# Projections of tiles 0 to 2 first, those of tile 3 in three parts, in a hybrid mLSTM and HGRN2 layer

## The edit

The unit order is p12 of tiles 0, 1 and 2 in full, then for each tile p3, output projection, four units of p12 of tile 3 and the sample tile (for tiles 0 to 2), and ff. Since their stages lie far apart now, the normed activations of tiles 1 to 3 go to DRAM (`hS`) and come back (`hload`). The one queue of generators becomes two, `a` and `n`, from which `pull` takes in turn; the rate is 1.0 throughout. The norms behind p3 and the final norms are pulled as pieces of lane `n`, some generators have extra `yield`s, and the last tile's final norm takes its sums of squares 512 columns at a time. The pages by which token-major matmuls and the norm's writes are ordered are those of one block of 128 tokens, where they were those of all 512. `p12` uses two or three staging buffers by argument, and other scratch places.

```diff
+        if T["kind"] == "p" and t > 0:
+            T["hS"] = dr("hS", (128, 16, 512), BF16)
...
-        T["hT"] = b_xt.v(16384, BF16, 16, 512) if t == 0 else (b_ht.v(0, BF16, 16, 512) if p else hTs)
+        T["hT"] = (b_ht.v(0, BF16, 16, 512), b_xt.v(16384, BF16, 16, 512), b_xt.v(0, BF16, 16, 512), b_ht.v(0, BF16, 16, 512), hTs)[t]
...
-    order = u12(0, 12) + u12(0, 10) + u3 + u4 + u12(10, 12) + uf
-    for t in (1, 2):
-        order += u3 + u4 + u12(0, 12) + uf
-    order += u3 + u4 + uf
+    fill = [(0, 4), (4, 8), (8, 12)]
+    order = u12(0, 12) * 3
+    for t in range(4):
+        order += u3 + u4 + (u12(*fill[t]) if t < 3 else []) + uf
...
-    bg = {"gens": [], "acc": 0.0, "rate": 1.0}
-
-    def pull():
-        while bg["gens"]:
-            try:
-                next(bg["gens"][0])
-                return True
-            except StopIteration:
-                bg["gens"].pop(0)
+    lanes = {"a": [], "n": []}
+    bg = {"acc": 0.0, "rate": 1.0, "last": "n"}
+
+    def pull(only=None):
+        names = [only] if only else (["n", "a"] if bg["last"] == "a" else ["a", "n"])
+        for nm_ in names:
+            q = lanes[nm_]
+            while q:
+                try:
+                    next(q[0])
+                    bg["last"] = nm_
+                    return True
+                except StopIteration:
+                    q.pop(0)
         return False
...
+    def tb_pages(v, k0, k1, t0, m):
+        if v.step != 1024 or m != 128:
+            return v.p(k0, k1)
+        return [v.buf.pages[(v.off + kc * 1024 + t0 * 2) // PAGE] for kc in range(k0, k1)]
+
+    def dense_tm(wt, src, t0, m):
         w, r_w = wt
         bank = nbank()
-        MM([(PSF(bank, 0, 512, m), [(src[:, kc, t0:t0 + m], w(kc, 0, 512)) for kc in range(16)])], r_w + r_src, PB[bank])
+        MM([(PSF(bank, 0, 512, m), [(src[:, kc, t0:t0 + m], w(kc, 0, 512)) for kc in range(16)])], r_w + tb_pages(src, 0, 16, t0, m), PB[bank])
...
-               PB[bank] + par.p(), dst.p(half * 8, half * 8 + 8))
+               PB[bank] + par.p(), tb_pages(dst, half * 8, half * 8 + 8, t0, LB))
...
-    def norm1(T, xviews, xnviews):
+    def norm1(T, xviews, xnviews, blocks=None):
...
-            yield from norm_block(xv[0:LB, :], xv.p(), LB, xnviews[b % 2], b, PO_GMIX, T["hT"], b * LB)
+            dst, t0 = (T["hT"], b * LB) if blocks is None else (blocks[b % 2], 0)
+            yield from norm_block(xv[0:LB, :], xv.p(), LB, xnviews[b % len(xnviews)], b, PO_GMIX, dst, t0)
+            if blocks is not None:
+                S.dma("sp", f"hs{b % 2}", T["hS"][:, :, b * LB:(b + 1) * LB], dst[:], dst.p(), DR("H", T["id"], b))
             if b + n < nb:
                 load(b + n)
-
-    def p12(ctxs, lo, hi, cvbuf, cvoff, pre=None):
+                yield
+        if T["kind"] == "p" and blocks is None and T["id"] > 0:
+            S.dma("sp", "hs0", T["hS"].rearrange("p a b -> p (a b)"), T["hT"][:].rearrange("p a b -> p (a b)"), T["hT"].p(),
+                  sum((DR("H", T["id"], b) for b in range(4)), []))
+
+    def hload(t):
+        T = tiles[t]
+        T["hT"] = b_ht.v(0, BF16, 16, 512)
+        S.dma("sp", "hld", T["hT"][:].rearrange("p a b -> p (a b)"), T["hS"].rearrange("p a b -> p (a b)"),
+              sum((DR("H", t, b) for b in range(4)), []), T["hT"].p())
...
             ACT(aref[:, 2, :], aref[:, 1, :], AF.Exp, aref.p(), aref.p())
             TT(kx[:], k_[:], w_[:], ALU.mult, k_.p() + w_.p(), kx.p())
             yield
+            if T.get("sp"):
+                yield
...
-    def p3(ctxs):
+    def p3(ctxs, hook):
         for i, (kind, u) in enumerate((("OM", 0), ("OM", 1), ("GH", 0), ("GH", 1))):
             (wt,) = ws_take([U_OM + i])
+            hook(i)
...
+        if junk is not None:
+            k4 = b if c["T"]["kind"] == "p" else 4
+            ACT(junk[0:LB, 0:512], xa, AF.Square, px, junk.p() + ssq4.p(), accum_out=ssq4[0:LB, k4, nb:nb + 1])
...
-    def norm2(c, b, xnoff):
+    def norm2(c, b):
         LB = c["LB"]
-        xn = b_rr.v(xnoff + (b % 2) * 4096, BF16, 2048)
+        xn = b_aa.v(8192 + (b % 2) * 4096, BF16, 2048)
...
+                    if c["T"]["kind"] == "s" and part == 0 and i == 0:
+                        drain("n")
...
-    def final_norm(c, b, gf, junk):
+            tm_units(ctxs, list(range(base + 4, base + 8)), "aT", part == NPART - 1, done, junk if part == NPART - 1 else None)
+
+    def final_norm(c, b, gf, junk, chunk=False):
         LB, sc = c["LB"], (4 + b if c["T"]["kind"] == "p" else 13)
+        k4 = b if c["T"]["kind"] == "p" else 4
         xbp, r_x, r_s = c["x"][0:LB, b, :], c["x"].p(b), ssq.p()
         sq = ssq[0:LB, sc:sc + 1]
-        ACT(junk[0:LB, :], xbp, AF.Square, r_x, junk.p() + r_s, accum_out=sq)
+        while lanes["a"] and not chunk:
+            yield
+        if chunk:
+            S.op("dve", lambda: dve_e.tensor_reduce(out=sq, in_=ssq4[0:LB, k4, :], axis=mybir.AxisListType.X, op=ALU.add), ssq4.p(), r_s)
+        else:
+            ACT(junk[0:LB, :], xbp, AF.Square, r_x, junk.p() + r_s, accum_out=sq)
         ACT(sq, sq, AF.Ln, r_s + eps_t.p(), r_s, scale=1.0 / D, bias=eps_t[0:LB, :])
         ACT(sq, sq, AF.Exp, r_s, r_s, scale=-0.5)
-        STT(xbp, xbp, sq, gf[0:LB, :], ALU.mult, ALU.mult, r_x + r_s + gf.p(), r_x)
-        S.dma("sp", f"y{c['T']['kind']}{b}", c["dst"][b * LB:(b + 1) * LB, :], xbp, r_x, ())
+        yield
+        n = 2 if chunk else 1
+        w = 2048 // n
+        for i in range(n):
+            cs = slice(i * w, (i + 1) * w)
+            r_xi = c["x"].buf.v(c["x"].off + b * 8192 + i * w * 4, F32, w).p()
+            STT(xbp[:, cs], xbp[:, cs], sq, gf[0:LB, cs], ALU.mult, ALU.mult, r_xi + r_s + gf.p(), r_xi)
+            S.dma("sp", f"y{c['T']['kind']}{b}{i}", c["dst"][b * LB:(b + 1) * LB, cs], xbp[:, cs], r_xi, ())
+        yield
...
-        bg["gens"].append(init_states())
+        lanes["a"].append(init_states())
+        lanes["n"].append(norm1(tiles[1], [b_rr.v(0, F32, 2048), b_rr.v(8192, F32, 2048)], [b_rr.v(16384, BF16, 2048), b_rr.v(20480, BF16, 2048)]))
...
-    x1v = [b_xt.v(0, F32, 2048)]
-    xn1v = [b_xt.v(8192, BF16, 2048), b_xt.v(12288, BF16, 2048)]
+        lanes["a"].append(rec_p(T))
+
+    for T in tiles + [TS_]:
+        T["rm_ready"] = lambda: None
+    for t in (1, 2):
+        tiles[t]["sp"] = True
     tiles[0]["rm_ready"] = lambda: start_rec(tiles[0])
-    bg["rate"] = 1.0
-    p12([tiles[0]], 0, 12, b_uh, 0, pre0)
+    p12([tiles[0]], 0, 12, b_uh, 0, 3, pre0)
     tiles[0]["rh_ok"] = True
-    n11 = norm1(tiles[1], x1v, xn1v)
-    for _ in n11:
-        pull()
-    tiles[1]["rm_ready"] = lambda: None
-    bg["rate"] = 1.5
-    p12([tiles[1]], 0, 10, b_uh, 0)
+    drain("n")
+    lanes["n"].append(norm1(tiles[2], [b_hg.v(8192, F32, 2048)], [b_uh.v(12288, BF16, 2048)]))
+    p12([tiles[1]], 0, 12, b_uh, 0, 3)
+    drain("n")
+    p12([tiles[2]], 0, 12, b_uh, 0, 3)
     drain()
+    gfv, junkv = b_rr.v(8192, F32, 2048), b_rr.v(16384, BF16, 2048)
+
+    def load_gf(v):
+        S.dma("sp", "gf", v[:], gfin_d.partition_broadcast(128), (), v.p())
+
+    def gf_gen():
+        load_gf(gfv)
+        yield
+
     for t in range(4):
         T = tiles[t]
         ctxs = [ctx_of(T)] + ([ctx_of(TS_)] if t == 3 else [])
         c0 = ctxs[0]
-        bg["rate"] = 1.0
-        if t == 0:
-            for b in range(2):
-                xload(c0, b)
-        else:
-            for c in ctxs:
-                for b in range(c["NB"]):
-                    xload(c, b)
-        p3(ctxs)
-        if t == 0:
-            for b in range(2, 4):
-                xload(c0, b)
-        if t + 1 < 4 and t >= 1:
-            xv = [b_rr.v(0, F32, 2048), b_rr.v(8192, F32, 2048)]
-            xnv = [b_rr.v(16384, BF16, 2048), b_rr.v(20480, BF16, 2048)]
-            bg["gens"].append(norm1(tiles[t + 1], xv, xnv))
-            if t + 1 == 3:
-                bg["gens"].append(norm1(TS_, xv, xnv))
-        xnoff = 12544 if t < 3 else 0
-
-        def p4_done(c, b):
-            bg["gens"].append(norm2(c, b, xnoff))
-        tm_units(ctxs, u4, "uT", True, p4_done)
-        if t == 0:
-            tiles[1]["rm_ready"] = lambda: None
-            p12([tiles[1]], 10, 12, b_rr, 0)
-        elif t < 3:
-            nT = [tiles[t + 1]] + ([TS_] if t + 1 == 3 else [])
-            for n_ in nT:
-                n_["rm_ready"] = lambda: None
-            drain_norm1 = [g for g in bg["gens"]]
-            while len(bg["gens"]) > 4:
-                pull()
-            p12(nT, 0, 12, b_rr, 0)
+
+        def hook(i):
+            if i in (2, 4, 7, 10):
+                if i == 2:
+                    drain("n")
+                xload(c0, (2, 4, 7, 10).index(i))
+            if i == 5 and t == 3:
+                xload(ctxs[1], 0)
+            if i == 0 and t == 0:
+                bl = [b_rr.v(20480, BF16, 16, 128), b_rr.v(24576, BF16, 16, 128)]
+                lanes["a"].append(norm1(tiles[3], [b_rr.v(8192, F32, 2048)], [b_rr.v(16384, BF16, 2048)], bl))
```

(104 more changed lines are left out.)

19 lines of the change are left out of this document (9 added, 10 removed).

## What the kernel has to compute

```python
h = rmsnorm(x, g_mix)                                # x: 2048 prompt tokens and 64 decode tokens a core, width 2048
qk_pre, v_m, o_m, if_pre, f_h, i_h, q_h, g_h, gate_a, gate_b = split(h @ w_in)
q_m, k_m = split(silu(causal_conv(qk_pre, w_conv)))
hm = mlstm_chunkwise(q_m, k_m, v_m, if_pre)          # carries C, n, m from block to block
oh = hgrn2_chunkwise(q_h, 1 - f, i_h, log f)         # carries S; f from f_h
y_a = (rmsnorm(hm) * sigmoid(o_m)) @ w_branch_a
y_b = (rmsnorm(oh) * silu(g_h)) @ w_branch_b
x = x + (sigmoid(gate_a) * y_a + sigmoid(gate_b) * y_b) @ w_out
h2 = rmsnorm(x, g_ffn)
x = x + square(relu(h2 @ w_ff1)) @ w_ff2
y = rmsnorm(x, g_final)
```

## Baseline

| what | value |
|---|---|
| time, median of 3 runs (range) | 4607.22 us (4587.4 to 4852.44) |
| the profiled execution: its own time; span of its slowest core | 4598.44 us; 4596.9 us |
| spans of the 8 cores | 4559.4 to 4596.9 us |
| PE busy | 4078.4 us (89%), 22402 matmuls |
| DVE busy; ACT busy | 1388.3 us (30%); 1285.0 us (28%) |
| chain that ended last | PE 75%, DMA 9%, DVE 6%, ACT 6%, issue 3% |

### Profiler output for the unedited kernel

How to read it: one execution, slowest core, us unless ns; L and a number is a source line. 1 busy time by engine, 2 the same in 40 slices (tenths; PEclk the granted TensorE clock), 3 DMA queues, 4 the chain that set the end, 5 groups by cost and what they waited for, 6 DMA issues and landing times.

```text
span 4596.9 us, 59879 instructions; the slowest of 8 cores (4559.4 to 4596.9 us)
## 1 busy us (share of the span) xinstructions
PE 4078.4 (89%) x22402; PEld 1959.7 (43%) x22402; DVE 1388.3 (30%) x2509; ACT 1285.0 (28%) x2492; POOL 276.2 (6%) x517
## 2 busy tenths in 40 slices
PE   6846589969999898989999898788998899999999
PEld 3323244434444344434444343334444445444444
DVE  3334531213531213403531213421453232210112
ACT  2334531133431211323431211323343321132112
POOL 0000000000000000000000000000000000000000
PEclk9868799989999999989999999889999999999999
DMA  8765479867887997977887997557787797666775
GB/s 167 151 133 100 87 131 161 150 127 148 156 146 139 205 161 151 172 149 147 153 152 135 204 160 155 114 115 142 148 163 148 152 203 140 112 122 128 128 128 115
DMA packets 132789, 666.12 MB, mean 145 GB/s; under 512 B 16048, under 2 KB 46264, under 8 KB 59480
## 3 DMA queue, kind: packets, MB, share of 16 engines
q0 software_dynamic: 73872, 536.94, 67.5%
q1 hardware_dynamic: 58632, 125.35, 8.2%
HBM read 1146.69 MB, written 52.45 MB: 261 GB/s over the span
## 4 chain that ended last, share of the span: by engine, by line
PE 75%; DMA 9%; DVE 6%; ACT 6%; issue 3%; SPq 0%; DVEq 0%; ACTq 0%; POOL 0%; POOLq 0%
PE psb L292 74%; DMA wslot<-wu 4%; ACT rr L261 3%; PE psb L300 1%; DMA rr<-gS 1%; DMA rr<-qS 1%; DMA xt<-xp 1%; ACT L261 1%; DVE rr L270 1%; DVE rr L278 1%; DVE rr L274 1%; DVE uh L278 1%; DMA fS<-aa 1%; DMA rr<-xp 1%; ACT uh L261 0%
## 5 line engine op out<-in xcount | busy, mean ns | idle before, releaser
L292 PE MATMUL psb<-uh,wslot 128*128 128x512 bf16 x4096 | 916.7, 383 | 8.1 <-ACT aa L261 3.9
L292 PE MATMUL psb<-wslot,aa 128*128 128x512 bf16 x4096 | 901.8, 380 | 15.1 <-ACT aa L261 14.9
L292 PE MATMUL psb<-ht,wslot 128*128 128x512 bf16 x3840 | 868.7, 388 | 42.3 <-DMA wslot<-wu 16.4
L292 PEld LDWEIGHTS psb<-uh,wslot 128*128 128x128 bf16 x4096 | 398.6, 99 | 482.6 <-issue 30.7
L292 PEld LDWEIGHTS psb<-wslot,aa 128*128 128x128 bf16 x4096 | 395.4, 98 | 487.2 <-issue 26.4
L292 PEld LDWEIGHTS psb<-ht,wslot 128*128 128x128 bf16 x3840 | 380.7, 100 | 511.2 <-issue 87.5
L270 DVE TENSOR_TENSOR xt<-psb,xt 128x512 f32<-128x512 f32 x320 | 221.1, 691 | 1075.6 <-PE psb L292 1075.6
L104 POOL DMA_DIRECT2D wslot<-wu x512 | 275.5, 543 | 4258.2 <-PE psb L292 3846.7
L261 ACT ACTIVATE rq<-psb 128x512 f32<-128x512 f32 (+1 forms) x320 | 166.6, 521 | 765.4 <-PE psb L292 755.0
L261 ACT ACTIVATE rr<-rr 128x512 f32<-128x512 f32 (+8 forms) x340 | 188.1, 556 | 383.3 <-DVE rr L270 119.7
L292 PE MATMUL psb<-xt,wslot 128*128 128x512 bf16 x1280 | 279.5, 380 | 0.0
(11 more groups left out here) (159 smaller groups left out, 2836.0 us busy)
## 6 DMA issues: line engine op xcount, KB each, us to landing
wslot<-wu POOLq DMA_DIRECT2D x512, 1024.0 KB, 13.7
xt<-xp SPq DMA_DIRECT2D x22, 1024.0 KB, 35.0
yp<-xt SPq DMA_DIRECT2D x16, 1024.0 KB, 19.3
rr<-xp SPq DMA_DIRECT2D x10, 1024.0 KB, 14.4
fS<-aa SPq DMA_DIRECT2D x16, 512.0 KB, 15.9
rr<-fS SPq DMA_DIRECT2D x16, 512.0 KB, 4.5
vS<-aa SPq DMA_DIRECT2D x8, 512.0 KB, 16.5
kS<-aa SPq DMA_DIRECT2D x8, 512.0 KB, 9.4
```

The costliest lines, as they stand in the source:

```text
L292: ins = pe_e.matmul(out, lhsT=l, rhs=r, start=(i == 0), stop=(i == n - 1))
```

## Forecast, written ahead of the run

TensorE was taken to bound the kernel, with 762 us lost to idle time and lower clock; gains of 135, 40 and 120 us, 295 us in sum, gave 4310 us, range 4220 to 4440.

## Timing with the edit

Run time went down by 3.0%.

| | before | after |
|---|---|---|
| time, median of 4 runs | 4598.5 us | 4460.46 us |
| profiled execution: own time; span of the slowest core | 4598.44; 4596.9 us | 4459.8; 4458.5 us |
| spans of the 8 cores | 4559.4 to 4596.9 us | 4406.2 to 4458.5 us |
| PE busy | 4078.4 us (89%) | 4056.9 us (91%) |
| PE idle (span less busy) | 518.5 us | 401.6 us |

The ratio of the times is 0.9702, with an interval of 0.9661 to 0.9742. Executions in which the cores of a die ran at a lower clock than the others are left out of every ratio here, not of the medians.

What follows compares the result with a forecast made beforehand.

Steps and rivals of the forecast that it cites:

- the opening: 230 to 575 us, tile 0's recurrence squeezed into ten units: 226 us lost, 60% or 135 us returning with 28 units.
- the hand-over to ff of tile 0: Gap at 920 to 1035 us after the output projection: loses 58 us, 40 us won by four units behind the norm.
- the rest: Later hand-overs, drains after p12 of tiles 2 and 3, final norms moved into lanes: a quarter of 478 us, 120 us.
- The bound: Whole kernel: TensorE bounds it, matmul work stays, and only idle TensorE time and its lower clock can come back.
- its 762 us: Whole span: estimated total loss, 518 us of idle TensorE time plus 244 us for the clock of 0.947.
- The other terms: Outside the opening: 40 us at the gap before ff of tile 0 and 120 us over later parts.
- The other side: Recurrence pieces beside p12 still make PE wait on DVE, clock near 0.8: about 4650 us; chance of slower 0.03.

## Afterwards

### Why the kernel became 138 us faster, and not 288

The forecast was 4310 us, made of 135 us won in the opening, 40 at the hand-over to ff of tile 0 and 120 in the rest. Measured are 4460 us, above its range of 4220 to 4440. That the kernel would be over 2% faster was right, with 3.0%, but only with the help of pieces that the forecast did not price: without them it is 2.0%.

**What the gain is.** The largest part that was isolated is not the order of the projections but six empty pieces in the gate part of the recurrence. Before, TensorE stood at the gates' first matmul in four waits, 82.3 us in all; after, 0.4 us are left. With those pieces taken out of the changed kernel the ratio to the kernel before went from 0.9702 to 0.9803, 46 us; the kernel before with nothing but those pieces ran at 0.9858, 65 us faster. They are 46 to 65 of the 138 us, and the forecast had no term for them. The remaining 72 to 92 us are shared by stages that the trace shows and no run isolates in full. The output projections are 42.6 us shorter in all: some 17 us of it by the block-wise page records, since with those alone put back three of the four took 5 to 6 us more, and much of the rest because the next tile's norm, with a wait of 11.3 us in tile 1's and one of 12.8 us in tile 2's, no longer stands in them. The p12 stages are 70.7 us shorter, part of it by the gate pieces. Of the 50 us that ff of tile 2 lost, little is real: with the recurrences of tile 3 and of the sample tile begun later that stage grew by 36.7 us and the kernel by 6. And p3 of tile 3 grew by 15 us.

**The bound: right.** The forecast had TensorE's dense work as the floor and idle TensorE time with its clock as all that can be won. Matmuls are 22402 in both, idle time went from 518.5 to 401.6 us, the clock from 0.947 to 0.963. But its 762 us were too many: it added the clock lost over whole stretches to the idle time in them, though a low clock takes nothing while TensorE stands (one wait of 28.1 us in the kernel after has a clock of 0.57). In 230 to 575 us it counted 226 us lost, where the stretch is only 345 - 608 x 0.215 = 214 us longer than its 608 dense matmuls, the recurrence's own matmuls included.

**The opening: wrong, and nearly all of the miss.** The step was that the opening's loss of 226 us comes from tile 0's recurrence squeezed into ten units, and that 60% of it, 135 us, returns when 28 units stand behind the gates. A slice of undisturbed dense work has 535 matmuls in 115 us, 215 ns each, so a unit of 64 takes 13.76 us; what a stage takes beyond that is its excess. (The Trainium skill, TensorE: Matmul & The Clock Gate, section "Wait — 56ns, not 53.3ns?", gives 215.7 ns for 512 columns at full clock; the trace agrees.) The excess of the opening was 606.2 - 22 x 13.76 = 303.5 us before and 750.5 - 36 x 13.76 = 255.1 us after: 48 us gained for 135. Counted for the same 36 units, p12 of tiles 0 to 2 wherever it stood, it is 830.8 - 750.5 = 80 us. And p3 of tile 0, where the norm of tile 3 now stands, went from 222.9 to 288.8 us, 66 us that the forecast did not have. Together the opening cost 18 us by the first count and gave 14 by the second, where 135 were forecast.

**Where its reading failed.** The loss before was in good part not the recurrence's. Between p12 of tile 0 and p12 of tile 1 stood the norm of tile 1, with a piece of the recurrence after each of its own and no dense group for 81.4 us, 58.4 of them idle (windows, core 1). The wait of 29.4 us, which the forecast took from the list as one on the recurrence (`sm`), is the transposition of that norm's first block, which waited for its load (chain of waits; timeline of ACT and of PE):

```profile
268.40:349.80 81.40, 23.00 (x172) 17.17 (x169) 31.18 (x60) 24.47 (x55) 1.05 (x2) 0.52 0.48 118
```

```profile
269.34 23.33 DMA xt<-xp
```

```profile
292.75 1.91 ACT L261 ACTIVATE xt<-xt 128x2048 bf16<-128x2048 f32 x1 [23.50 <-DMA xt<-xp]
298.25 1.01 PE L300 MATMUL psb<-ident_b,xt 128*128 128x128 bf16 x8 [29.38 <-DVE sm L270]
```

In the kernel after this norm stands beside p12 of tile 0, which takes 231.9 us for 317.1; the gate pieces are 22 to 30 of these 85 us (they alone, in the kernel before, took 309.1 to 286.9 us on one core; without them the changed kernel has 255 for 225), and the rest goes with the moved norm, which no run isolates.

**What the opening is held by.** Three runs bear on it. With tile 0's recurrence left out the three p12 stages took 90 us less, but TensorE's idle time in them fell only from 125 to 99 us; the rest is busy time. The same kind of recurrence in ff costs 497.4 - 32 x 13.76 = 57 us, nearly all its own matmuls, so some 33 us of the 90 are due to its standing beside projections. That is a lower bound, for without it two other waits grew to 28.9 and 19.9 us. With the norms of tiles 2 and 3 left out the kernel's span fell by 70 us; on one core followed through, 36 us of it in p12 of tile 2 and 33 us in p3 of tile 0. With only more distance between those norms and their loads, work and order kept, the kernel took 36 us less (0.9702 to 0.9623): that much of the loss is the way of a load, the first one issued behind a store on SyncE and landing after 28.18 us, with only a few dense groups in between. Before, the norms of tiles 2 and 3 stood in the output projection and p12 of the tile ahead; they were moved, and their cost with them.

**The other terms: right in sum, by luck.** Forecast were 40 and 120, 160 in all; measured are 138.4 + 17.5 = 156 us, or 124 by the second count. But the gap at 920 to 1035 us, for which the 40 stood, was read as the hand-over to ff: of its 40.4 us idle 31.8 are the wait for tile 1's gates, inside ff of tile 0, which began at 963.8 us. It was the empty pieces that took it away, and not the four units in front: with those units there and the pieces taken out it was still 28.2 us, and with the pieces alone it was gone. And the final norms, which the forecast counted among the parts that pay, gave nothing by moving into a lane: p3 of tiles 1 and 2, at whose start they now stand, took 241 and 244 us before and 242 and 240 after, with TensorE idle for 16 and 19 us before and for 16 and 14 after.

**The other side: near.** It was that pieces beside p12 go on making TensorE wait on VectorE. They did, with clocks of 0.89 and 0.91 where 0.8 was feared, and it did not outweigh the rest.

**What stays open.** How much the block-wise page records give in the whole (18 us more without them, intervals overlapping), what the moved norm of tile 1 gives by itself, and what holds TensorE for the 99 us that stay idle in the opening without tile 0's recurrence, the conv's VectorE work or the norms; no run took the conv away.

### What to carry to other kernels

Where pieces of a side task are woven into a fixed program order, count the dense groups between a load's issue and its first use on the main engine, and compare them with the load's time to landing in that stretch; an empty piece is no instruction at all, and six of them gave 65 us here. When a wait is put down to an engine, look what that engine itself waited for: the longest wait of the opening, 29.4 us, was listed under VectorE and was a load. Before counting a stage's idle time as gain, ask which piece stands in it, do not count a low clock over idle time, and ask where work that leaves a stage will stand next: here the norms' new place took most of the opening's gain back. Judge by the kernel's time, since one stage's gain of 37 us was 6 us in the whole.

### What the runs showed of the hardware

A wait costs more than itself. In p3 of tile 0 the idle time rose from 222.90 - 221.16 = 2 us to 288.80 - 235.06 = 54 us, and the stage by 66 us: the granted clock of the stretch went from 1.00 to 0.91, between the two levels of 2.4 and 1.2 GHz. In the 6 us behind each of the four waits of 28.0, 6.9, 6.9 and 7.4 us it was 0.75, 0.70, 0.68 and 0.70, and 16 dense matmuls took 4.64 to 5.17 us where 16 take 3.6 us elsewhere; 10.6 us of dense work from 835.2 us on ran at 1.00. In the opening of the kernel before it was 0.81 and 0.82.

The time from issue to landing of a load of 1 MB was 28.18 us for the first of the four loads of tile 3's norm, issued right behind the stores of `fS`, and 7.89 to 8.57 us for the other three, issued behind one store of `hS` each. A load of 16 KB, that of the gates in the kernel before, took 30 us, also behind a store of `fS`. That the store ahead is the reason is not shown by a run of its own.
